# Weight sums of a seven-product down projection by accumulating transfers

## The edit

Sums of weight blocks are no longer made by DVE but by transfers that POOL issues and that add to their destination. Block 0 is loaded a second time, into `t2s`. The sums of the activations' forms move from POOL to DVE. The products come in another order, and the tail of an up slab before a down slab is spread over more of its products. The waits follow; the diff is cut to its core.

```diff
-PRODUCTS = ("P1", "P2", "P6", "Q5", "P7", "Q3", "Q4")
+PRODUCTS = ("P1", "P2", "Q5", "P6", "Q3", "P7", "Q4")
...
+            def load_extra(d):
+
+                e, w = DOWN.index(d), 2 * width(d)
+                if e:
+                    sp.wait_ge(u_lo, U_LO + unit_of(DOWN[e - 1], "Q4") + 1)
+                sp.dma_start(t2s[:, 0:w], wblocks[block_index(d, 0), :, 0:w]).then_inc(ext_in, 16)
...
-                if name in ("P6", "Q5"):
-                    act.wait_ge(t_dve, T_DVE + 2 * e + (1 if name == "Q5" else 2))
-                elif name in ("P7", "Q4"):
-                    act.wait_ge(t_late, T_LATE + 2 * e + (1 if name == "P7" else 2))
+                if name == "Q5":
+                    act.wait_ge(t1_in, T1_IN + 16 * e + 16)
+                elif name == "P7":
+                    act.wait_ge(t3_in, T3_IN + 16 * e + 16)
+                elif name in ("P6", "Q4"):
+                    act.wait_ge(t24_in, T24_IN + 32 * e + (16 if name == "P6" else 32))
...
-            def weight_sums(d):
-
-                e, w = DOWN.index(d), 2 * width(d)
-                dve.wait_ge(blk_in[2], BLK_IN[2] + 16 * LOADS[d, 2])
-                tt(rawb[0][:, 0:w], rawb[0][:, 0:w], rawb[2][:, 0:w], ALU.add).then_inc(t_dve, 1)
-                dve.wait_ge(blk_in[3], BLK_IN[3] + 16 * LOADS[d, 3])
-                dve.wait_ge(t_dve, T_DVE + 2 * e + 1)
-                tt(t2s[:, 0:w], rawb[0][:, 0:w], rawb[3][:, 0:w], ALU.add).then_inc(t_dve, 1)
-
-            def later_sum(d, name):
-
-                w = 2 * width(d)
-                if name == "P2":
-                    dve.wait_ge(t_dve, T_DVE + 2 * DOWN.index(d) + 2)
-                    out, a, b = rawb[2], rawb[2], rawb[3]
-                else:
-                    dve.wait_ge(u_lo, U_LO + unit_of(d, "P6") + 1)
-                    dve.wait_ge(blk_in[1], BLK_IN[1] + 16 * LOADS[d, 1])
-                    out, a, b = t2s, t2s, rawb[1]
-                tt(out[:, 0:w], a[:, 0:w], b[:, 0:w], ALU.add).then_inc(t_late, 1)
...
+            def form_sums(layer, f):
+
+                dve.wait_ge(h_ready, layer * NF + f + 1)
+                ch.link(tt(fs[:, 4, :], fs[:, 1, :], fs[:, 3, :], ALU.subtract))
+                tt(fs[:, 1, :], fs[:, 0, :], fs[:, 1, :], ALU.subtract)
+                ch.link(tt(fs[:, 5, :], fs[:, 4, :], fs[:, 0, :], ALU.subtract))
+                tt(fs[:, 6, :], fs[:, 2, :], fs[:, 5, :], ALU.add).then_inc(hf_sum, 1)
...
-                elif g is not None:
+                        if g % 2:
+                            form_sums(layer, g)
+                for n in low_at(FIRST[d] + j):
+                    unit_low(n)
+                if kind == "down" and g is not None:
                     if j == 0:
                         evacuate_up(d - 1)
-                    if j == 2:
+                    if j == 1:
+                        convolve(d - 1)
+                    if j == 3:
                         gated(d - 1)
-                    if j == 5:
+                    if j == 4:
+                        form_sums(layer, g)
+                    if j == 6:
                         forms_low(layer, g // 2)
-                for n in low_at(FIRST[d] + j):
-                    unit_low(n)
...
+            def first_sums(d):
+
+                e, w = DOWN.index(d), 2 * width(d)
+                add = lambda out, src: pool.dma_start(out[:, 0:w], src, accum_op=ALU.add)
+                pool.wait_ge(u_lo, U_LO + unit_of(d, "P1") + 1)
+                add(rawb[0], wblocks[block_index(d, 2), :, 0:w]).then_inc(t1_in, 16)
+                pool.wait_ge(blk_in[2], BLK_IN[2] + 16 * LOADS[d, 2])
+                pool.wait_ge(blk_in[3], BLK_IN[3] + 16 * LOADS[d, 3])
+                add(rawb[2], rawb[3][:, 0:w]).then_inc(t3_in, 16)
+                pool.wait_ge(t3_in, T3_IN + 16 * e + 16)
+                pool.wait_ge(ext_in, EXT_IN + 16 * e + 16)
+                add(t2s, rawb[2][:, 0:w]).then_inc(t24_in, 16)
+
+            def last_sum(d):
+
+                w = 2 * width(d)
+                pool.wait_ge(u_lo, U_LO + unit_of(d, "P6") + 1)
+                pool.wait_ge(blk_in[1], BLK_IN[1] + 16 * LOADS[d, 1])
+                pool.dma_start(t2s[:, 0:w], rawb[1][:, 0:w], accum_op=ALU.add).then_inc(t24_in, 16)
...
-                if g is not None and g % 2:
-                    form_sums(layer, g)
+                if kind == "down":
+                    last_sum(d)
+                if d + 1 in DOWN and DS[d + 1][1] == layer:
+                    first_sums(d + 1)
```

More of the change, by code:

```diff
@@ L146, with block_index @@
 LOADS = loads()
+def block_index(d, b):
+    return sum(len(blocks_of(e)) for e in range(d)) + blocks_of(d).index(b)
 DOWN = [d for d in range(NDS) if DS[d][0] == "down"]
@@ L471, in build_step @@
         ev_dve, EV_DVE = sc_free, 8
-        t_dve, T_DVE = cmp_done, 32
-        t_late, T_LATE = lg_done, 32
+        t1_in, T1_IN = kv_in[0], 64
+        t3_in, T3_IN = kv_in[1], 64
+        t24_in, T24_IN = kv_in[2], 64
+        ext_in, EXT_IN = p_done, 32
         hf_sum, HF_SUM = ix_done, 4
@@ L623, in _ @@
             load(13, 1)
-            def load_blocks(d):
-                kind, layer, f, _ = DS[d]
-                w = 2 * width(d)
[L629 to L638, removed]
-                        else:
[L640 to L645, removed]
@@ new lines, in block_free, with load_block @@
+            def block_free(d, b):
+                e = max(e for e in range(d) if b in blocks_of(e))
+                if DS[e][0] == "up":
+                    sp.wait_ge(u_lo, U_LO + FIRST[e] + b % 2 + 1)
+                elif b == 1:
+                    sp.wait_ge(t24_in, T24_IN + 32 * DOWN.index(e) + 32)
+                else:
+                    sp.wait_ge(u_lo, U_LO + unit_of(e, {0: "Q5", 2: "P7", 3: "Q3"}[b]) + 1)
+            def load_block(d, b):
+                kind, layer, f, _ = DS[d]
+                if kind == "up" and f < 2:
+                    sp.wait_ge(w_hi, (13, 25)[layer] + f)
+                    sp.wait_ge(w_lo, (13, 25)[layer] + f)
+                else:
+                    block_free(d, b)
+                w = 2 * width(d)
+                sp.dma_start(rawb[b][:, 0:w], wblocks[block_index(d, b), :, 0:w]).then_inc(blk_in[b], 16)
@@ new lines, in load_extra @@
+            def load_extra(d):
[3 more added lines that the diff above has]
+                sp.dma_start(t2s[:, 0:w], wblocks[block_index(d, 0), :, 0:w]).then_inc(ext_in, 16)
+            def load_blocks(d):
+                if DS[d][0] == "up":
+                    for b in blocks_of(d):
+                        load_block(d, b)
+                elif DS[d - 1][0] == "up":
+                    load_block(d, 0)
+                    load_block(d, 1)
+                    load_extra(d)
+                    load_block(d, 2)
+                    load_block(d, 3)
+                else:
+                    for b in (0, 3, 2, 1):
+                        load_block(d, b)
+                    load_extra(d)
@@ L667, in _ @@
             sp.wait_ge(u_lo, U_LO + unit_of(FFN_END[0], "Q5") + 1)
-            sp.wait_ge(t_late, T_LATE + 12)
+            sp.wait_ge(t24_in, T24_IN + 32 * 6)
             load(S0["in_c"], 0)
-            sp.wait_ge(u_lo, U_LO + unit_of(FFN_END[0], "Q3") + 1)
+            sp.wait_ge(u_lo, U_LO + unit_of(FFN_END[0], "P7") + 1)
             load(S0["in_c"] + 1, 1)
@@ L939, in ffn_step @@
                 g = tail_of(d)
-                if g is not None and j == (0 if kind == "up" else 1):
+                if g is not None and j == (0 if kind == "up" else 2):
                     act.wait_ge(conv_done, layer * NF + g + 1)
                     act.activation(t1[:], t1[:], ACT.Gelu_apprx_tanh).then_inc(gel_done, 1)
-                if g is not None and g % 2 and j == (1 if kind == "up" else 4):
+                if g is not None and g % 2 and j == (1 if kind == "up" else 5):
                     act.wait_ge(hf_sum, HF_SUM + (layer * NF + g + 1) // 2)
@@ L951, in down_squares @@
                 d = FFN_END[layer] - 1 + g // 2
-                act.wait_ge(ev_dve, EV_DVE + EV[d, "Q4" if g % 2 else "Q3"])
+                act.wait_ge(ev_dve, EV_DVE + EV[d, "Q4" if g % 2 else "P7"])
+                if g == 0:
+                    act.wait_ge(gbuf_free, (layer + 1) * (NF + 2))
                 first = 4 * (g // 2) + 1 - g % 2
@@ L975, in ffn @@
                             if layer == 0 and j == 4:
-                                act.wait_ge(unit_mm, UNIT_MM + unit_of(d, "P7") + 1)
+                                act.wait_ge(unit_mm, UNIT_MM + unit_of(d, "Q3") + 1)
                                 split(S0["in_c"], 0)
@@ L2154, in unit_low @@
                     .then_inc(u_lo, 1)
[L2155 to L2158, removed]
             def split_next(s):
@@ L2213, in evacuate_up, with convolve @@
                 tt(fs[:, 2 * r:2 * r + 2, :], u, halves(rstd[:]), ALU.mult).then_inc(ev_dve, 1)
+            def convolve(d):
+                kind, layer, f, _ = DS[d]
```

(9 more changed lines are left out.)

## What the kernel has to compute

```python
def conv_ffn(hn, buf, w_up, cw, cb, w_down):
    g, u = split_cols(hn @ w_up, (D_FF, D_FF))
    gc, new_buf = causal_dwconv(g, buf, cw, cb)
    return (jax.nn.gelu(gc) * u) @ w_down, new_buf
```

## Baseline

| what | value |
|---|---|
| time, median of 3 runs | 1288.14 us (1287.69 to 1289.79) |
| the profiled execution: its own time | 1288.63 us |
| the profiled execution: span | 1286.9 us |
| TensorE matmuls busy | 1231.6 us (96%) |
| TensorE weight loads busy | 1189.2 us (92%) |
| DVE busy | 884.5 us (69%) |
| ACT busy | 465.3 us (36%) |
| POOL busy | 241.3 us (19%) |
| transfers of the SP queue (q1) | 107.68 MB, 25.7% of 16 engines' span |
| transfers of the POOL queue (q0) | 10.54 MB, 2.4% of 16 engines' span |

### One profiled run, no edit

How to read it: one execution, slowest core, us unless ns; L and a number is a source line. 1 busy time by engine, 2 the same in 40 slices (tenths; PEclk the granted TensorE clock), 3 DMA queues, 4 the chain that set the end, 5 groups by cost and what they waited for, 6 DMA issues and landing times.

```text
span 1286.9 us, 23663 instructions
## 1 busy us (share of the span) xinstructions
PE 1231.6 (96%) x9878; PEld 1189.2 (92%) x9878; DVE 884.5 (69%) x1519; ACT 465.3 (36%) x578; POOL 241.3 (19%) x325
## 2 busy tenths in 40 slices
PE   5999998899999999999989899999999999999897
PEld 5979995578999999999989899999999999999897
DVE  5468897776365688566678864556666966656985
ACT  5242336652243234233233453334323432222432
POOL 1101002135223222122220220033222302122100
PEclk9999999999999999999989999999999999999997
DMA  6573312023043213323212332122322132321131
GB/s 222 166 126 134 130 34 81 1 88 114 1 154 99 84 49 135 110 85 99 83 66 73 104 132 99 66 98 67 115 92 89 66 132 83 99 83 66 66 105 67
DMA packets 36432, 121.05 MB, mean 94 GB/s; under 512 B 8968, under 2 KB 10312, under 8 KB 31976
## 3 DMA queue, kind: packets, MB, share of 16 engines
q1 hardware_dynamic: 31576, 107.68, 25.7%
q0 software_dynamic: 2048, 10.54, 2.4%
q10 hardware_dynamic: 2704, 1.35, 0.4%
HBM read 115.94 MB, written 3.61 MB: 93 GB/s over the span
## 4 chain that ended last, share of the span: by engine, by line
PE 79%; DVE 12%; issue 5%; ACT 2%; POOL 1%; DMA 0%; DVEq 0%; SPq 0%; ACTq 0%; POOLq 0%
PE ps L1546 12%; PE ps L1547 12%; PE ps L1549 12%; PE ps L1226 4%; PE ps L1571 4%; PE ps L1572 4%; PE ps L1573 4%; PE ps L1229 4%; PE ps L1227 3%; PE ps L1093 2%; PE ps L1094 2%; PE ps L1096 2%; DVE ul L2153 2%; PE ps L1498 2%; PE ps L1175 2%
## 5 line engine op out<-in xcount | busy, mean ns | idle before, releaser
L1546 PE MATMUL ps<-xh,uh 128*128 128x260 f32 x1408 | 368.5, 283 | 0.0
L1547 PE MATMUL ps<-xl,uh 128*128 128x260 f32 x1408 | 367.8, 283 | 0.0
L1549 PE MATMUL ps<-xh,ul 128*128 128x260 f32 x1408 | 282.7, 282 | 0.0
L1546 PEld LDWEIGHTS ps<-xh,uh 128*128 128x128 f32 x1408 | 265.6, 189 | 0.1
L1547 PEld LDWEIGHTS ps<-xl,uh 128*128 128x128 f32 x1408 | 265.0, 188 | 0.1
L893 ACT ACTIVATE uh<-rawb 128x1024 fp32r<-128x1024 f32 (+1 forms) x148 | 151.5, 1029 | 245.2 <-PE ps L1549 148.6
L1549 PEld LDWEIGHTS ps<-xh,ul 128*128 128x128 f32 x1408 | 216.8, 188 | 0.0
L2153 DVE TENSOR_TENSOR ul<-rawb,uh 128x1024 fp32r<-128x1024 f32 (+1 forms) x148 | 176.2, 1194 | 58.5 <-ACT uh L893 58.2
L1571 PE MATMUL ps<-h_ring,uh 128*128 128x260 f32 x560 | 161.5, 288 | 15.0 <-DVE res L2240 15.0
L1572 PE MATMUL ps<-h_ring,uh 128*128 128x260 f32 x560 | 160.5, 287 | 0.0
L1573 PE MATMUL ps<-h_ring,ul 128*128 128x260 f32 x560 | 160.3, 286 | 0.0
(11 more groups left out here) (360 smaller groups left out, 2242.9 us busy)
## 6 DMA issues: line engine op xcount, KB each, us to landing
rawb<-in_wblocks SPq DMA_DIRECT2D x120, 512.0 KB, 3.5
w_raw<-in_wstream SPq DMA_DIRECT2D x26, 1024.0 KB, 5.1
rawb<-in_wblocks SPq DMA_DIRECT2D x16, 384.0 KB, 3.6
res<-in_x_t SPq DMA_DIRECT2D x4, 520.0 KB, 7.8
out_y<-yt SPq DMA_DIRECT2D x8, 260.0 KB, 2.2
tab<-bias_by_distance SPq DMA_DIRECT2D x16, 128.0 KB
wor<-in_wstream SPq DMA_DIRECT2D x4, 512.0 KB, 5.8
wm<-in_sgu_w ACTq DMA_DIRECT2D x1, 512.0 KB, 3.4
```

Of the source, the lines that this page charges most:

```text
L1546: pe.matmul(out[h], wh, xh[:, k, cols], start=(k == 0), stop=False)
L1547: pe.matmul(out[h], wh, xl[:, k, cols], start=False, stop=False)
L1549: ins = pe.matmul(out[h], wl, xh[:, k, h * HT:(h + 1) * HT], start=False, stop=(k == 7))
```

## A guess before measuring

The prediction took TensorE to bound the kernel, with 15 to 17 us of down-slab waits to win. It expected the transfers to fit narrowly and about 12 us to be kept: 1276 us, range 1266 to 1302.

## Timing with the edit

The edit cost 3.8% of the run time.

The changed kernel took 1336.36 us (median of 4 runs, 1333.96 to 1340.7) against 1288.29 us before (median of 4): ratio 1.0375, 95% interval 1.0343 to 1.0407, 48 us slower. The profiled execution took 1338.4 us, its span is 1336.7 us.

What follows compares the result with a forecast made beforehand.

Steps and rivals of the forecast that it cites:

- The bound: Both feed-forward stages: TensorE limits the kernel, busy in 96% of the span, standing still only in the down slabs.
- the prize: Down slabs: TensorE's overlapping waits for low halves (15.5 us) and product additions (15.0 us), 15 to 17 us to win.
- two sums in the loop: Down slab of 20 us: two sums, one 3.5 us load and two 2.3 us conversions fit narrowly, 16 to 20 us.
- The size of a sum: POOL's 512 KB transfers in down slabs: about 4.1 us each, about 5.9 us if accumulating halves the rate.
- The bound of 5.9 us: POOL's 512 KB adding transfer in down slabs: about 5.9 us if the accumulating read halves the rate.
- The rival: Eight back-to-back slabs: half-rate sums and 25% more loads, triple sum 3.5 us late; 1301 us; chance of slower 0.34.
- What DVE was relieved of: Twelve down slabs: four weight sums of about 1.15 us each leave DVE, some 50 us.
- the 0.35 us estimated: Form sums moved from POOL to DVE, mostly in up slabs: 0.35 us a piece, 31 us for 88.

## Afterwards

### Why the prediction was wrong

**The main cause.** The change made the kernel 48 us slower (1336.4 against 1288.3 us) because the weight sums, made by adding transfers that wait for each other, take longer than the slab that they must fit into. Each slab has four: the first sum (block 2 added to block 0, for product Q5), the pair sum (block 3 added to block 2, for P7), the triple sum (the pair added to block 0 in `t2s`, for P6) and the last sum (block 1 added to that, for Q4). The loop from one last sum to the next took 27.6 us in the slab that was followed, where TensorE's seven products take 20.2, and all eight such loops ran over. Two runs show it from two sides. With one sum of the four, the pair sum, made by DVE in place of a transfer, the kernel took 1291.8 us; with all four transfers as plain copies of the same size and with the same waits (the sums left out), 1291.0 us. Either way the loop becomes shorter (22.3 us in the first, 23.6 in the second), and about 45 of the 48 us are gone. Not all of the 48 us is standing still: TensorE's idle time before the down products grew by 39.4 us and its busy time by 10.9 us, with the lower granted clock behind the pauses as part of that.

**The bound was right, and half of the prize was found.** The prediction read TensorE as the bound and its waits in the down slabs, 15 to 17 us, as all that could be won. With form sums on DVE, the tail spread and neither transfers nor a new order, the kernel took 1280.6 us: 7.7 us of the prize were there. No run shows what taking the weight sums off DVE wins by itself, without the transfers' waits.

**The step that failed: two sums in the loop.** The prediction set two transfers of 4.1 to 5.9 us, one load of 3.5 us and two conversions of 2.3 us against a slab of 20 us, found 16 to 20 us, and took it to fit. It counted two sums where three stand in series; with a third at its own 5.9 us its sum would have come to 25.8 us. It overlooked what two queues put into the loop by their order. ACT converts in order, so the next slab's P1 comes behind Q4, which waits for the last sum. POOL issues in order, so the pair sum comes behind the first sum, which waits for P1's low half (this second order alone held it up by 1.6 us in the slab that was followed, for its block 2 had landed only that long before). So the loop is last sum 4.9 us, conversions of Q4 and P1 and DVE's work between them 5.4 us, first sum's issue and pair sum 8.4 us, triple sum 6.3 us, conversion of P6 2.6 us: three sums in series.

**The size of a sum was about right alone, too low in company.** The bound of 5.9 us, for adding at half the rate of a copy, covers the last sum (median 4.7 us of the eight with 512 KB) and just about the triple sum (6.0 us); a copy into `t2s` took 3.1 us. Issued half a microsecond after another sum, the pair sum took 7.9 us in the slab that was followed; as a plain copy in the same place it took 6.3 us (median of eight), so that most of this is the company and not the adding. The Trainium skill, page "DMA: Bandwidth & Descriptors", section "Anatomy of one DMA — SWDGE (gpsimd) path", fits a transfer of POOL's queue by 2.0 us plus its bytes over 436 KB per us, an estimate of 3.2 us for 512 KB; the copies into `t2s` agree with 3.1 us, the copies and sums in company and the adding transfers do not.

**The rival had the late triple sum, at a quarter of its price.** The prediction's way to a loss was adding transfers at half the rate that share the engines with more loads, and so a triple sum 3.5 us late in eight slabs: 28 us less 15 won, 1301 us, 13 us slower where 48 were measured. The loop that was followed ran 7.4 us over, more than double the 3.5, and 7.7 us at most were shown to set against it. It did not count the company that made the pair sum long, the first sum issued just ahead of it.

**The step that was left out: the order of the products.** The prediction named the new order nowhere in its sum. Q4 is added up in the accumulator bank of P7 and must wait until DVE has added P7 to the result; the old order had Q3 between the two, the new one has nothing. With all sums on DVE the kernel took 1312.4 us in the new order and 1280.6 us in the old one, 31.8 us for the order alone, with waits of up to 5.1 us at Q4 and the lower granted clock behind them. With the sums by transfers it is the other way round: 1366.6 us in the old order, 1336.4 in the new. The order buys the transfers time and pays for it at Q4, so that the prices do not add: the transfers cost 86.0 us in the old order and 23.9 in the new.

**What DVE was relieved of was not what TensorE waited for.** DVE's busy time fell from 884.5 to 861.6 us, and TensorE still waited on DVE's low halves and additions, which stood behind the late sums: DVE itself waited 176.0 us for high halves from ACT, 62.5 us before. The form sums took 0.43 us a piece on DVE, not the 0.35 us estimated.

### What to carry to other kernels

When work moves from an engine to transfers, write down the loop in which a transfer's result comes back to let the next one start, with every queue that works in order as a member of it, and set its length against the period of the engine that bounds; busy time on the relieved engine says nothing of it. When products of a chain share a bank, count how many other products lie between one and the next that must wait for it: a new order that lets a late operand come can bring two of them side by side.

### What the runs showed of the hardware that was not expected

An adding transfer from POOL of 512 KB landed in 5.3 us (median of those into `t2s`) where a plain copy with the same waits took 3.1. POOL's record of the issue is longer too, 0.86 against 0.53 us, but POOL's next instruction began 0.52 to 0.55 us behind either.

Two transfers issued within about half a microsecond ran beside each other at a loss, adding or not: the second took 7.4 us (median of eight, in the changed kernel with the products in the old order) as a sum and 6.3 us as a plain copy. With the pair sum on DVE, the triple sum took 7.3 to 7.7 us where it went out 0.5 to 0.7 us behind the first sum, and 4.6 to 5.9 us where it went out 2.2 us or more behind it (all 512 KB). Yet plain loads on the other queue landed in 4.4 us in the down slabs before and after, with the engines' share at 62% (462 to 532 us of the changed kernel's span) against 28% in the same stretch before, so the added traffic as such took nothing from them.

Behind a pause of 5.1 us, in the kernel with all sums on DVE in the new order, the granted clock stood at 0.50 for 3.4 us, and one product took 4.6 us in place of 2.9: the pause cost a third more than its own length.
